# Spreading the Q/K/V projection of the next head pair over explicit ticks inside the attention loop of a hybrid encoder block

## The chip, the cores and the metric

The kernel runs on the 8 cores of one Trainium2 chip. Each core works on two of the 16 sequences of the batch, with all weights, and no data passes between cores. The time is that of the slowest core, in microseconds (us). Engines are TensorE (matmul, PE in the profile), ScalarE (ACT), VectorE (DVE), GpSimd (POOL) and SyncE (SP); the last two issue transfers here. Each engine works through its own instructions in program order and waits on semaphores.

## The reference

One encoder block: an adaLN-modulated RMS norm, an input projection whose columns feed an mLSTM branch, a forgetting-attention branch (FoX) and gates, an output projection, and a gated MLP with a short convolution. The change touches the FoX branch alone. Per sequence it has 16 heads of 64 columns and 2048 positions:

```
fq = rms_norm(fq.reshape(B, S, 16, 64), fox_q_norm_w)
fk = rms_norm(fk.reshape(B, S, 16, 64), fox_k_norm_w)
...
logits = einsum("bhqd,bhkd->bhqk", q, k) * scale + Fcum[query] - Fcum[key]
p = softmax(where(mask, logits, -inf))
out = einsum("bhqk,bhkd->bhqd", p, v)
```

`Fcum` is a cumulative sum of log forget gates over positions. The mask is causal.

## The kernel before

The program is written out by Python loops into one list of instructions for each engine. A helper notes for each operation which buffers it reads and writes and puts the semaphore waits in. The names stand for buffers: `bk0` to `bk7` are the eight PSUM banks, 128 x 512 fp32 each. A transfer waits for earlier writers and readers of the buffer that it names, so transfers into one buffer run one after another.

The FoX stage of a sequence goes over 8 pairs of heads. For each pair the projection makes `qaug`, `kaug` (for each head 64 rows of normed q or k, and further rows that carry the forget sums in three bf16 parts, the `NP` rows, and constants) and `vaug`. These are double-buffered by pair. The attention of a head, `fox_att`, has four groups of 512 queries with 4, 8, 12 and 16 blocks of 128 keys. For block i it issues the score matmul of block i + 2 (three score banks, `bk0` to `bk2`), the exponential of block i into `pT` (ScalarE), and the PV matmul of block i (TensorE, into `bk3` or `bk4`). The last four blocks of a group lie on the diagonal; they are 512, 384, 256 and 128 queries wide and have a mask matmul. At the end of a group VectorE takes the reciprocal of the softmax sums from the PV bank and multiplies (`rden`, `hfT`).

The projection of the next pair, `fox_proj_gen(p + 1)`, is a Python generator. It is resumed once after each key block (`next(gen, None)`), that is 40 times in a head and 80 times in a pair, and what it issues between two `yield`s falls between two blocks in every engine's program order. The call after block i of the pair, counted from 0 over both heads, is called call (or tick) i here. The last pair has no projection beside it, and that of the first pair runs before the attention.

The projection of a pair has 8 units (four 512-column parts of Q, then of K) and 4 V groups. A unit is: eight matmuls into bank 5 or 6 (by turns); Square to `sq` (ScalarE); one matmul with block-diagonal ones into `bk7`; Ln and Exp to `rs` (ScalarE); and two scalings on VectorE, one for each head, that read the unit's bank and write `qaug` or `kaug`. The matmuls of the next unit but one write the same bank and so wait for these scalings. A V group is 32 matmuls of 128 columns into bank 5 or 6 and two ScalarE copies into `vaug`. At the end twelve row transfers from SP put the `NP` rows into `kaug` and `qaug`.

Of the kernel before, what the change touches and what calls it, by code (L numbers as in the profile page):

```python
# [9 lines left out]
AF = mybir.ActivationFunctionType  # L10
ALU = mybir.AluOpType
# [6 lines left out]
KC = 8  # L18
FF = 2816
NF = 22  # L20
EPS = 1e-6
# [122 lines left out]
def build_program(nseq=2, stop_after=99, dbg=None, fox_limit=99):  # L144
# [25 lines left out]
    out = nc.dram_tensor("out", [2, S, D], F32, kind="ExternalOutput").ap()  # L170
# [12 lines left out]
    with contextlib.ExitStack() as st0:  # L183
        P = Prog(nc, st0)
# [7 lines left out]
        bk = [st0.enter_context(nc.psum_tensor(f"bk{i}", [128, 512], F32)) for i in range(8)]  # L192
        BK = [f"bk{i}" for i in range(8)]
# [4 lines left out]
        def I(name, *a, **kw):  # L198
            return lambda e: getattr(e, name)(*a, **kw)  # L199

        def mm(out_ap, pairs, reads, writes):
            n = len(pairs)
            fns = []
            for i, (l, r) in enumerate(pairs):
                fns.append(I("matmul", out_ap, lhsT=l, rhs=r, start=(i == 0), stop=(i == n - 1)))
            P.op("pe", fns, reads, writes)

        def act(out_ap, in_ap, func, reads, writes, bias=None, scale=None, accum_out=None):
            kw = {}
            if bias is not None:  # L210
                kw["bias"] = bias
            if scale is not None:
                kw["scale"] = scale
            if accum_out is not None:
                kw["accum_out"] = accum_out
            P.op("act", I("activation", out=out_ap, in_=in_ap, func=func, **kw), reads, writes)
# [5 lines left out]
        bdones = SB(st0, "bdones", [128, 128], BF16)  # L222
# [10 lines left out]
        for i4 in range(4):  # L233
            P.op("pool", I("tensor_copy", out=mask4[:, i4 * 128:(i4 + 1) * 128], in_=mask01[:]), ["mask01"], ["mask4"])
        P.op("pool", I("tensor_scalar", out=maskb[:], in0=mask01[:], scalar1=-1.0, scalar2=30000.0,
                                               op0=ALU.add, op1=ALU.mult), ["mask01"], ["maskb"])
# [16 lines left out]
        fqw_s = SB(st0, "fqw_s", [128, 1], F32)  # L253
        fkw_s = SB(st0, "fkw_s", [128, 1], F32)
# [6 lines left out]
        hT = SB(st0, "hT", [128, KC, S], BF16)  # L261
# [8 lines left out]
        with contextlib.ExitStack() as st:  # L270
# [24 lines left out]
            for b in range(2):  # L295
                P.op("dve", I("scalar_tensor_tensor", out=a1[:, :, b], in0=adaT[:, 8:16, b], scalar=1.0, in1=n1w[:],
                                                                  op0=ALU.add, op1=ALU.mult), ["adaT", "n1w"], ["a1"])
                P.op("dve", I("scalar_tensor_tensor", out=a2[:, :, b], in0=adaT[:, 32:40, b], scalar=1.0, in1=n2w[:],
                                                                  op0=ALU.add, op1=ALU.mult), ["adaT", "n2w"], ["a2"])
            for i in range(4):  # L300
                P.op("dve", I("tensor_tensor", out=grow[:, i * 512:(i + 1) * 512], in0=bk[1 + i][0:2, :],
                                                           in1=bgate[:, i * 512:(i + 1) * 512], op=ALU.add),
# [49 lines left out]
        def hT_keys(t):  # L352
            return [f"hT{j}" for j in range(4 * t, 4 * t + 4)]

        for b in range(nseq):
# [57 lines left out]
            with contextlib.ExitStack() as st2:  # L413
# [7 lines left out]
                with contextlib.ExitStack() as st:  # L421
# [22 lines left out]
                    for h in range(4):  # L444
# [4 lines left out]
                        with contextlib.ExitStack() as sp:  # L449
# [23 lines left out]
                            pj = 0  # L473
                            for (wt, wkey, dst, dkey, scl) in ((wq, wqk, qT, "qT", 1.0 / 16), (wk, wkk, kT, "kT", 1.0)):
                                for c in range(2):
                                    for t in range(4):
                                        ts_ = slice(t * 512, (t + 1) * 512)
                                        pb = 4 + pj % 2
# [3 lines left out]
                            for j2 in range(NB // 2):  # L482
                                pb = 4 + pj % 2
                                pj += 1
                                for jj in range(2):
                                    j = j2 * 2 + jj
# [3 lines left out]
                            for g4 in range(4):  # L490
# [3 lines left out]
                                for jj in range(4):  # L494
                                    j = g4 * 4 + jj
# [14 lines left out]
                            for g4 in range(4):  # L510
                                gs = slice(g4 * 512, (g4 + 1) * 512)
                                fns = []
                                for jj in range(4):
                                    j = g4 * 4 + jj
# [20 lines left out]
                        with contextlib.ExitStack() as sl:  # L535
# [9 lines left out]
                            for j in range(NB):  # L545
                                s2 = j % 2
# [6 lines left out]
                                for c in range(2):  # L553
                                    ub = 4 + s2 * 2 + c
                                    P.op("dve", I("scalar_tensor_tensor", out=Cf[:, c, :], in0=Cf[:, c, :], scalar=sta[:, DCY, j:j + 1], in1=bk[ub][:, 0:257],
                                                                                                 op0=ALU.mult, op1=ALU.add), [f"Cf{c}", "staD", BK[ub]], [f"Cf{c}"])
# [18 lines left out]
                            for j in range(NB):  # L575
                                s2 = j % 2
# [13 lines left out]
                NP_ = SB(st3b, "NP", [20, 3, S], BF16)  # L590
                gates(False, True, NP_=NP_)

                with contextlib.ExitStack() as st:
                    qaug = [[SB(st, f"qaug{s}{i}", [128, S], BF16) for i in range(2)] for s in range(2)]
                    kaug = [[SB(st, f"kaug{s}{i}", [128, S], BF16) for i in range(2)] for s in range(2)]
                    vaug = [SB(st, f"vaug{s}", [128, NB, 192], BF16) for s in range(2)]
# [4 lines left out]
                    def ld_f(p):  # L601
                        i = p % 2
                        P.dma("pool", wq2_[i][:], w_in_v[:, :, O_FQ + 128 * p:O_FQ + 128 * p + 128], f"ld_wq2{i}", (), [f"wq2{i}"])
                        P.dma("pool", wk2_[i][:], w_in_v[:, :, O_FK + 128 * p:O_FK + 128 * p + 128], f"ld_wk2{i}", (), [f"wk2{i}"])
                        P.dma("pool", wv2_[i][:], w_in_v[:, :, O_FV + 128 * p:O_FV + 128 * p + 128], f"ld_wv2{i}", (), [f"wv2{i}"])
                    ld_f(0)
                    sq = [SB(st, f"sq{i}", [128, 512], BF16) for i in range(2)]
                    rs = [SB(st, f"rs{i}", [128, 512], F32) for i in range(2)]
# [9 lines left out]
                    cnt3 = {"sq": 0, "pj": 0}  # L618
# [4 lines left out]

                    def fox_proj_gen(p):
                        s_ = p % 2
                        lo = 0
                        wq2, wk2, wv2 = wq2_[p % 2], wk2_[p % 2], wv2_[p % 2]
                        if p + 1 < 8:
                            ld_f(p + 1)
                        for (wt, wkey, aug, akey, wcol) in ((wq2, f"wq2{p % 2}", qaug, "qaug", fqw_s), (wk2, f"wk2{p % 2}", kaug, "kaug", fkw_s)):  # L630
                            for t in range(4):
                                ts_ = slice(t * 512, (t + 1) * 512)
                                pb = 5 + cnt3["pj"] % 2
                                cnt3["pj"] += 1
                                i2 = cnt3["sq"] % 2
                                cnt3["sq"] += 1
                                mm(bk[pb][:], [(wt[:, k, lo:lo + 128], hT[:, k, ts_]) for k in range(KC)], [wkey] + hT_keys(t), [BK[pb]])
                                yield
                                yield
                                act(sq[i2][:], bk[pb][:], AF.Square, [BK[pb]], [f"sq{i2}"])  # L640
                                yield
                                mm(bk[7][:], [(bdones[:], sq[i2][:])], ["bdones", f"sq{i2}"], [BK[7]])
                                yield
                                act(rs[i2][:], bk[7][:], AF.Ln, [BK[7]], [f"rs{i2}"], bias=EPS, scale=1.0 / 64)
                                act(rs[i2][:], rs[i2][:], AF.Exp, [f"rs{i2}"], [f"rs{i2}"], scale=-0.5)
                                yield
                                for hh in range(2):
                                    pr = slice(hh * 64, hh * 64 + 64)
                                    P.op("dve", I("scalar_tensor_tensor", out=aug[s_][hh][0:64, ts_], in0=bk[pb][pr, :], scalar=wcol[pr, 0:1],
                                                  in1=rs[i2][pr, :], op0=ALU.mult, op1=ALU.mult),  # L650
                                         [BK[pb], f"rs{i2}", "fqw_s", "fkw_s"], [f"{akey}{s_}{hh}"])
                        for g4 in range(4):
                            pb = 5 + cnt3["pj"] % 2
                            cnt3["pj"] += 1
                            for jj in range(4):
                                j = g4 * 4 + jj
                                mm(bk[pb][:, jj * 128:(jj + 1) * 128], [(hT[:, k, j * 128:(j + 1) * 128], wv2[:, k, lo:lo + 128]) for k in range(KC)],
                                   [f"wv2{p % 2}", f"hT{j}"], [BK[pb]])
                            yield
                            yield  # L660
                            pv = bk[pb][:].rearrange("p (j c) -> p j c", c=128)
                            act(vaug[s_][:, g4 * 4:g4 * 4 + 4, 0:64], pv[:, :, 0:64], AF.Identity, [BK[pb]], [f"vaug{s_}"])
                            act(vaug[s_][:, g4 * 4:g4 * 4 + 4, 128:192], pv[:, :, 64:128], AF.Identity, [BK[pb]], [f"vaug{s_}"])
                        for hh in range(2):
                            h = 2 * p + hh
                            for r3 in range(3):
                                P.dma("sp", kaug[s_][hh][64 + r3:65 + r3, :], NP_[4 + h:5 + h, r3, :], f"ld_ka{s_}{hh}", ["NP"], [f"kaug{s_}{hh}"])
                                P.dma("sp", qaug[s_][hh][67 + r3:68 + r3, :], NP_[4 + h:5 + h, r3, :], f"ld_qa{s_}{hh}", ["NP"], [f"qaug{s_}{hh}"])

                    cnt_a = {"s": 0, "p": 0, "o": 0}  # L670

# [63 lines left out]
                with contextlib.ExitStack() as st:  # L735
# [5 lines left out]
                    for c in range(KC):  # L741
                        half, cl = c // 4, (c % 4) * 128
                        for t in range(4):
                            ts_ = slice(t * 512, (t + 1) * 512)
                            pb = n4 % 4
                            i2 = n4 % 2
# [4 lines left out]
                                                                                             in1=sg[i2][:], op0=ALU.mult, op1=ALU.mult),  # L751
# [204 lines left out]
```

How the kernel before makes its waits and increments, by code:

```python
    def _emit_waits(self, eng, deps):  # L69
        for k, v in deps.items():
            if self.waited[eng].get(k, 0) >= v:
                continue
            self.waited[eng][k] = v
            sem = self.sem[k]
            self.q[eng].append(lambda e, sem=sem, v=v: e.wait_ge(sem, v))
# [8 lines left out]
    def op(self, eng, fns, reads=(), writes=()):  # L84
        if not isinstance(fns, (list, tuple)):
            fns = [fns]
        self._emit_waits(eng, self._deps(eng, reads, writes))
        sem = self.sem[eng]
        self.cnt[eng] += 1
        n = self.cnt[eng]
        for f in fns[:-1]:
            self.q[eng].append(f)
        last = fns[-1]
        self.q[eng].append(lambda e, last=last, sem=sem: last(e).then_inc(sem, 1))
        self._mark(eng, n, reads, writes)
        return n
# [1 line left out]
    def dma(self, qeng, out, in_, semkey, reads=(), writes=()):  # L98
        self.dma_sem(semkey)
        self._emit_waits(qeng, self._deps(None, reads, writes))
        sem = self.sem[semkey]
        self.cnt[semkey] += 16
        v = self.cnt[semkey]
        self.q[qeng].append(lambda e, out=out, in_=in_, sem=sem: e.dma_start(out=out, in_=in_).then_inc(sem, 16))
        self._mark(semkey, v, reads, writes)
        return v
```

## Time and profile before

| | us |
|---|---|
| median of 2 runs | 5206.33 |
| lowest and highest of them | 5133.64, 5279.02 |
| the profiled execution | 5140.62 |
| its span on the slowest core (core 7) | 5139.0 |
| spans of the 8 cores | 5101.2 to 5139.0 |
| TensorE matmul busy | 3597.9 (70%) |
| VectorE busy | 2317.5 (45%) |
| ScalarE busy | 2208.7 (43%) |

The profile is of one execution, on its slowest core. The busy times are over the whole span, which has several stages; the FoX stage runs from about 817 to 1490 us for the first sequence and from about 3332 to 4005 us for the second. Matmul ends are modelled: a matmul of 512 columns shows 0.38 us though the next may start 0.215 us after it. The granted clock is a share of 2.4 GHz, 0.50 being the 1.2 GHz level.

### The profile page before, as it was taken

How to read it: one execution, taken by the hardware profiler on the slowest of the kernel's cores; microseconds unless marked ns; L12 is line 12 of the kernel's file. 1: busy time of each engine (PE TensorE's matmuls, PEld its weight loads, DVE VectorE, ACT ScalarE, POOL GpSimd, SP SyncE). 2: the span in 40 equal slices, each digit the busy share in tenths (PEclk: the TensorE clock that was granted, in tenths of full speed). 3: DMA queues.
4: the chain of work that ended last, by engine and by line, in shares of the span. 5: the costliest groups of instructions: out<-in, count | busy, mean ns of one | idle time of the engine just before them, and what ended most of it. 6: DMA issues, size and time to landing. Idle time of an engine off the chain costs nothing.

```text
span 5139.0 us, 63516 instructions; the slowest of 8 cores (5101.2 to 5139.0 us)
## 1 busy us (share of the span) xinstructions
PE 3597.9 (70%) x18368; PEld 1631.8 (32%) x18368; DVE 2317.5 (45%) x3126; ACT 2208.7 (43%) x4766; POOL 202.3 (4%) x245
## 2 busy tenths in 40 slices
PE   2566636777778954788756666477777798557878
PEld 1333313333333421333323333133333343223333
DVE  1333354545442243756633443444545333447474
ACT  1433434656551122636543443256656212247272
POOL 0000000000000000000000000000000000010000
PEclk7677769999999976999977666699999898779999
DMA  7311011010013225434232000201000331264342
GB/s 132 58 13 13 1 13 14 10 12 7 2 18 50 33 86 107 61 74 74 42 111 25 13 13 1 20 9 12 10 6 1 50 50 37 90 95 58 90 55 65
DMA packets 261317, 209.71 MB, mean 41 GB/s; under 512 B 75002, under 2 KB 230778, under 8 KB 260990
## 3 DMA queue, kind: packets, MB, share of 16 engines
q0 software_dynamic: 230464, 120.80, 19.0%
q1 hardware_dynamic: 30526, 84.85, 5.0%
q8 instruction: 169, 2.77, 0.2%
q14 instruction: 158, 1.29, 0.1%
HBM read 292.05 MB, written 33.55 MB: 63 GB/s over the span
## 4 chain that ended last, share of the span: by engine, by line
PE 46%; ACT 17%; DVE 16%; issue 14%; DMA 6%; ACTq 1%; DVEq 0%; POOL 0%; POOLq 0%; SPq 0%
PE bk L199 46%; ACT pT L199 6%; DVE cg L199 3%; DVE cv L199 3%; ACT cg L199 3%; DVE gT L199 2%; DMA wdn<-w_down 2%; ACT hT L199 2%; ACT Cb L199 1%; DMA wa<-w_ada 1%; DVE x L199 1%; DVE rden L199 1%; ACT rs L199 1%; DVE kaug L199 1%; DVE vwa L199 1%
## 5 line engine op out<-in xcount | busy, mean ns | idle before, releaser
L199 ACT ACTIVATE pT<-bk 128x512 bf16<-128x512 f32 (+3 forms) x1280 | 611.2, 533 | 191.0 <-PE bk L199 185.8
L199 PE MATMUL bk<-pT,vaug 128*128 128x512 bf16 (+3 forms) x1280 | 442.8, 346 | 296.0 <-ACT pT L199 261.6
L199 DVE RECIPROCAL rden<-bk 64x512 f32<-64x512 f32 x128 | 429.4, 3355 | 426.2 <-PE bk L199 426.1
L199 PE MATMUL bk<-hT,wug 128*128 128x512 bf16 x1408 | 338.9, 384 | 246.2 <-ACT cg L199 157.9
L199 PE MATMUL bk<-qaug,kaug 128*128 128x512 bf16 (+3 forms) x1280 | 406.1, 347 | 1.0 <-issue 0.2
L199 DVE SCALAR_TENSOR_TENSOR cg<-ug,convw,cg 128x512 f32<-128x512 f32 x352 | 264.6, 752 | 277.6 <-ACT cg L199 258.9
L199 PE MATMUL bk<-wdn,gT 128*128 128x512 bf16 x1408 | 312.8, 386 | 41.9 <-DVE gT L199 41.9
L199 PE MATMUL bk<-hT,wuv 128*128 128x512 bf16 x1408 | 335.6, 381 | 0.2 <-DMA wuv<-w_up 0.2
L199 PE MATMUL bk<-hT,wq 128*128 128x512 bf16 x1024 | 268.0, 420 | 95.0 <-DMA wq<-w_in 48.8
L199 PEld LDWEIGHTS bk<-pT,vaug 128*128 128x128 bf16 x1280 | 123.1, 96 | 628.9 <-issue 618.0
L199 PE MATMUL bk<-wv,hT 128*128 128x128 bf16 (+1 forms) x3072 | 281.3, 238 | 41.4 <-DVE kaug L199 3.2
L199 DVE SCALAR_TENSOR_TENSOR cv<-uv,convw,cv 128x512 f32<-128x512 f32 x352 | 263.4, 748 | 23.1 <-ACT cv L199 3.7
L199 PEld LDWEIGHTS bk<-hT,wug 128*128 128x128 bf16 x1408 | 128.2, 98 | 453.1 <-issue 324.6
L199 PEld LDWEIGHTS bk<-wv,hT 128*128 128x128 bf16 x3072 | 218.6, 98 | 106.2 <-issue 88.6
L199 PE MATMUL bk<-hT,wk 128*128 128x512 bf16 x1024 | 237.6, 384 | 1.0 <-DVE qaug L199 0.5
L199 ACT ACTIVATE cg<-bk,convb,convw 128x512 f32<-128x512 f32 x176 | 137.3, 780 | 195.6 <-DVE gT L199 195.6
L199 ACT ACTIVATE ug<-bk 128x512 f32<-128x512 f32 x176 | 105.5, 599 | 268.0 <-PE bk L199 256.0
L199 PEld LDWEIGHTS bk<-wdn,gT 128*128 128x128 bf16 x1408 | 139.5, 99 | 215.2 <-issue 54.8
L199 PE MATMUL bk<-vwa,ktm 128*128 128x257 bf16 x256 | 81.9, 400 | 179.7 <-DVE vwa L199 179.3
L199 PEld LDWEIGHTS bk<-hT,wuv 128*128 128x128 bf16 x1408 | 138.6, 99 | 170.2 <-issue 6.7
L199 ACT ACTIVATE sq<-bk 128x512 bf16<-128x512 f32 x128 | 76.5, 598 | 268.7 <-PE bk L199 268.7
L199 DVE COPY ktm<-bk 128x1024 bf16<-128x1024 bf16 x32 | 22.1, 692 | 371.3 <-PE bk L199 368.7
(168 smaller groups left out, 5361.6 us busy)
## 6 DMA issues: line engine op xcount, KB each, us to landing
wug<-w_up POOLq DMA_DIRECT2D x44, 512.0 KB, 6.1
wuv<-w_up POOLq DMA_DIRECT2D x44, 512.0 KB, 7.9
xs<-x SPq DMA_DIRECT2D x32, 512.0 KB, 3.6
xr<-x SPq DMA_DIRECT2D x32, 512.0 KB, 4.1
out<-x SPq DMA_DIRECT2D x32, 512.0 KB, 2.9
xq<-out SPq DMA_DIRECT2D x32, 512.0 KB, 4.3
out<-ot SPq DMA_DIRECT2D x32, 512.0 KB, 2.9
wa<-w_ada POOLq DMA_DIRECT2D x4, 3072.0 KB, 29.2
```

What stands on the lines that cost most here:

```text
L199: return lambda e: getattr(e, name)(*a, **kw)
```

## The change

The generator first gathers its pieces in a table by tick and then issues them tick by tick, with one `yield` after each. A unit's five pieces stand three ticks apart and units start seven ticks apart, so that two units overlap: the next unit's matmuls are issued before the Ln, Exp and scalings of this one. Before, a unit had all five pieces in five ticks (matmuls, nothing, Square, ones-matmul, Ln and Exp) with its scalings in the tick that starts the next unit, and a V group had two. The V groups now start at ticks 56, 63, 68 and 73, with their copies three ticks on. The last piece falls at tick 76 of 80; before, the generator ended at call 48. The twelve row transfers move from the end to tick 1. Banks and small buffers are now numbered from the unit, in the same turns as before. The core of the diff:

```diff
-                                mm(bk[pb][:], [(wt[:, k, lo:lo + 128], hT[:, k, ts_]) for k in range(KC)], [wkey] + hT_keys(t), [BK[pb]])
-                                yield
-                                yield
-                                act(sq[i2][:], bk[pb][:], AF.Square, [BK[pb]], [f"sq{i2}"])
-                                yield
-                                mm(bk[7][:], [(bdones[:], sq[i2][:])], ["bdones", f"sq{i2}"], [BK[7]])
-                                yield
-                                act(rs[i2][:], bk[7][:], AF.Ln, [BK[7]], [f"rs{i2}"], bias=EPS, scale=1.0 / 64)
-                                act(rs[i2][:], rs[i2][:], AF.Exp, [f"rs{i2}"], [f"rs{i2}"], scale=-0.5)
-                                yield
-                                for hh in range(2):
...
+                        sched = {}
+
+                        def at(tick, fn):
+                            sched.setdefault(tick, []).append(fn)
+                        u = 0
...
+                                pb = 5 + u % 2
+                                i2 = u % 2
+                                t0 = 7 * u
+
+                                def s0(wt=wt, wkey=wkey, ts_=ts_, pb=pb, t=t):
+                                    mm(bk[pb][:], [(wt[:, k, 0:128], hT[:, k, ts_]) for k in range(KC)], [wkey] + hT_keys(t), [BK[pb]])
+
+                                def s1(pb=pb, i2=i2):
+                                    act(sq[i2][:], bk[pb][:], AF.Square, [BK[pb]], [f"sq{i2}"])
+
+                                def s2(i2=i2):
+                                    mm(bk[7][:], [(bdones[:], sq[i2][:])], ["bdones", f"sq{i2}"], [BK[7]])
+
+                                def s3(i2=i2):
+                                    act(rs[i2][:], bk[7][:], AF.Ln, [BK[7]], [f"rs{i2}"], bias=EPS, scale=1.0 / 64)
+                                    act(rs[i2][:], rs[i2][:], AF.Exp, [f"rs{i2}"], [f"rs{i2}"], scale=-0.5)
+
+                                def s4(aug=aug, akey=akey, wcol=wcol, ts_=ts_, pb=pb, i2=i2):
+                                    for hh in range(2):
+                                        pr = slice(hh * 64, hh * 64 + 64)
+                                        P.op("dve", I("scalar_tensor_tensor", out=aug[s_][hh][0:64, ts_], in0=bk[pb][pr, :], scalar=wcol[pr, 0:1],
+                                                      in1=rs[i2][pr, :], op0=ALU.mult, op1=ALU.mult),
+                                             [BK[pb], f"rs{i2}", "fqw_s", "fkw_s"], [f"{akey}{s_}{hh}"])
+                                for si, fn in enumerate((s0, s1, s2, s3, s4)):
+                                    at(t0 + 3 * si, fn)
+                                u += 1
+                        for g4, t0 in enumerate((56, 63, 68, 73)):
+                            pb = 5 + g4 % 2
...
+                            at(t0, v0)
+                            at(t0 + 3, v1)
+
+                        def dmas():
...
+                        at(1, dmas)
+                        for tick in range(max(sched) + 1):
+                            for fn in sched.get(tick, ()):
+                                fn()
                             yield
```

`v0` issues the 32 matmuls of a V group and `v1` its two copies; `dmas` holds the twelve row transfers unchanged.

## Rows read from the trace of the kernel before

**Rows 1.** The page's chain that ended last, shares by engine.

```profile
PE 46%; ACT 17%; DVE 16%; issue 14%; DMA 6%; ACTq 1%; DVEq 0%; POOL 0%; POOLq 0%; SPq 0%
```

**Rows 2.** Busy time by stretch: PE, PEld, DVE, ACT, POOL, clock, DMA share, GB/s.

```profile
817.00:1490.00 673.00, 505.66 (x2944) 222.18 (x2942) 342.52 (x240) 412.91 (x866) 14.00 (x16) 0.98 0.08 8
```

**Rows 3.** Who waited for whom, 817 to 1490 us: total, times, longest.

```profile
PE bk L199 <- ACT pT L199: 130.7, 167, 1.9
...
ACT pT L199 <- PE bk L199: 93.7, 66, 4.1
```

**Rows 4.** Timeline, VectorE, reciprocals that end a head: start, duration, [idle before].

```profile
904.66 3.35 DVE L199 RECIPROCAL rden<-bk 64x512 f32<-64x512 f32 x1 [5.40 <-PE bk L199]
...
1435.53 3.35 DVE L199 RECIPROCAL rden<-bk 64x512 f32<-64x512 f32 x1 [5.12 <-PE bk L199]
...
1485.24 3.35 DVE L199 RECIPROCAL rden<-bk 64x512 f32<-64x512 f32 x1 [5.16 <-PE bk L199]
...
1082.84 3.35 DVE L199 RECIPROCAL rden<-bk 64x512 f32<-64x512 f32 x1 [5.07 <-PE bk L199]
...
1133.67 3.36 DVE L199 RECIPROCAL rden<-bk 64x512 f32<-64x512 f32 x1 [3.13 <-PE bk L199]
...
1169.66 3.35 DVE L199 RECIPROCAL rden<-bk 64x512 f32<-64x512 f32 x1 [5.12 <-PE bk L199]
```

**Rows 5.** Timeline, a group of twelve blocks without projection, and the next's first scores.

```profile
976.31 0.81 PE L199 MATMUL bk<-qaug,kaug 128*128 128x512 bf16 x3
...
976.79 6.16 ACT L199 ACTIVATE pT<-bk 128x512 bf16<-128x512 f32 x12 [1.22 <-PE bk L199]
...
977.64 0.38 PE L199 MATMUL bk<-pT,vaug 128*128 128x512 bf16 x1 [0.51 <-ACT pT L199]
...
983.50 0.81 PE L199 MATMUL bk<-qaug,kaug 128*128 128x512 bf16 x3
```

**Rows 6.** Timeline, one Q unit inside the attention.

```profile
923.65 0.60 ACT L199 ACTIVATE rs<-bk 128x512 f32<-128x512 f32 x1 [0.50 <-PE bk L199]
...
924.34 0.63 ACT L199 ACTIVATE rs<-rs 128x512 f32<-128x512 f32 x1
924.88 1.56 ACT L199 ACTIVATE pT<-bk 128x512 bf16<-128x512 f32 x3
...
925.71 0.38 PE L199 MATMUL bk<-pT,vaug 128*128 128x512 bf16 x1 [1.56 <-ACT pT L199]
...
925.92 1.89 PE L199 MATMUL bk<-hT,wq 128*128 128x512 bf16 x8
...
927.91 0.60 ACT L199 ACTIVATE sq<-bk 128x512 bf16<-128x512 f32 x1 [1.47 <-PE bk L199]
```

**Rows 7.** Timeline, a reciprocal, the scalings behind it, and V groups.

```profile
957.12 3.36 DVE L199 RECIPROCAL rden<-bk 64x512 f32<-64x512 f32 x1 [3.13 <-PE bk L199]
...
961.30 1.53 DVE L199 SCALAR_TENSOR_TENSOR kaug<-bk,fkw_s,rs 64x512 bf16<-64x512 f32 x2
...
962.98 1.36 PE L199 MATMUL bk<-wv,hT 128*128 128x128 bf16 x16 [0.21 <-DVE kaug L199]
...
970.85 2.88 PE L199 MATMUL bk<-wv,hT 128*128 128x128 bf16 x32
```

**Rows 8.** Busy time of a 5 us stretch; timeline rows in it and from 1837.

```profile
945.00:950.00 5.00, 4.96 (x14) 1.66 (x14) 0.93 (x2) 1.84 (x5) 0.00 (x0) 0.66 0.00 0
...
945.27 3.52 PE L199 MATMUL bk<-hT,wk 128*128 128x512 bf16 x8
...
1837.21 1.01 PE L199 MATMUL bk<-ident_bf,xnb 128*128 128x128 bf16 x8 [5.33 <-ACT hT L199]
1838.01 6.01 PE L199 MATMUL bk<-wot,mgT 128*128 128x512 bf16 x16
```

**Rows 9.** Timeline, the row transfers of the first projection, first and last.

```profile
808.34 0.60 SPq L104 DMA_DIRECT2D kaug<-NP  x1
...
818.38 0.50 SPq L104 DMA_DIRECT2D qaug<-NP  x1
```

More of the change, by code:

```diff
@@ L625, in fox_proj_gen @@
                         s_ = p % 2
-                        lo = 0
                         wq2, wk2, wv2 = wq2_[p % 2], wk2_[p % 2], wv2_[p % 2]
@@ L632, in fox_proj_gen @@
                                 ts_ = slice(t * 512, (t + 1) * 512)
[L633 to L636, printed above, removed]
-                                mm(bk[pb][:], [(wt[:, k, lo:lo + 128], hT[:, k, ts_]) for k in range(KC)], [wkey] + hT_keys(t), [BK[pb]])
-                                yield
-                                yield
-                                act(sq[i2][:], bk[pb][:], AF.Square, [BK[pb]], [f"sq{i2}"])
@@ L641, in fox_proj_gen @@
-                                yield
-                                mm(bk[7][:], [(bdones[:], sq[i2][:])], ["bdones", f"sq{i2}"], [BK[7]])
-                                yield
-                                act(rs[i2][:], bk[7][:], AF.Ln, [BK[7]], [f"rs{i2}"], bias=EPS, scale=1.0 / 64)
-                                act(rs[i2][:], rs[i2][:], AF.Exp, [f"rs{i2}"], [f"rs{i2}"], scale=-0.5)
-                                yield
-                                for hh in range(2):
[L648 to L658, printed above, removed]
-                            yield
[L660 to L668, printed above, removed]
+                                pb = 5 + u % 2
+                                i2 = u % 2
@@ new lines, in fox_proj_gen, with v0, v1 @@
+                                for si, fn in enumerate((s0, s1, s2, s3, s4)):
[3 more added lines that the diff above has]
+                            pb = 5 + g4 % 2
+                            def v0(g4=g4, pb=pb):
+                                for jj in range(4):
+                                    j = g4 * 4 + jj
+                                    mm(bk[pb][:, jj * 128:(jj + 1) * 128], [(hT[:, k, j * 128:(j + 1) * 128], wv2[:, k, 0:128]) for k in range(KC)],
+                                       [f"wv2{p % 2}", f"hT{j}"], [BK[pb]])
+                            def v1(g4=g4, pb=pb):
+                                pv = bk[pb][:].rearrange("p (j c) -> p j c", c=128)
+                                act(vaug[s_][:, g4 * 4:g4 * 4 + 4, 0:64], pv[:, :, 0:64], AF.Identity, [BK[pb]], [f"vaug{s_}"])
+                                act(vaug[s_][:, g4 * 4:g4 * 4 + 4, 128:192], pv[:, :, 64:128], AF.Identity, [BK[pb]], [f"vaug{s_}"])
+                            at(t0, v0)
+                            at(t0 + 3, v1)
@@ new lines, in dmas @@
+                        def dmas():
+                            for hh in range(2):
+                                h = 2 * p + hh
+                                for r3 in range(3):
+                                    P.dma("sp", kaug[s_][hh][64 + r3:65 + r3, :], NP_[4 + h:5 + h, r3, :], f"ld_ka{s_}{hh}", ["NP"], [f"kaug{s_}{hh}"])
+                                    P.dma("sp", qaug[s_][hh][67 + r3:68 + r3, :], NP_[4 + h:5 + h, r3, :], f"ld_qa{s_}{hh}", ["NP"], [f"qaug{s_}{hh}"])
+                        at(1, dmas)
```

## The prediction

> **What bounds the kernel now.** I read the page's chain first: TensorE holds 46% of it, ScalarE 17%, VectorE 16%, "issue" 14% [rows 1]. That is an average over stages, so I went to the attention stage alone, which runs twice: in the first stretch of 673 us (the second is like it) TensorE is busy 506, ScalarE 413, VectorE 342, at a granted clock of 0.98 of the 2.4 GHz level [rows 2]. No engine is full. The engine's waits say why: 130.7 us of TensorE's idle time there was ended by an exponential (pT), 93.7 us of ScalarE's by a matmul before an exponential [rows 3]. It is a handshake in program order between two engines.
>
> The ends of the attention groups give the price of a pair of heads. Each group ends with a reciprocal on VectorE, so its start marks the end. Six pairs with a projection inside, between the first two rows, take 88.5 us each (the second sequence repeats it); the last pair, with none, 49.7 [rows 4]. A projection thus costs 38.8 us a pair, and there are 14 in all. One pair without half-clock stretches takes 86.8: 50.8 in its first head, where all of Q and K is projected, 36.0 in the second [rows 4].
>
> **The steady part, by walking the queues.** I place each instruction at the latest of: its engine free, its operand ready. Prices from rows: 512-column matmuls 0.215 us apart, so eight projection matmuls (M8) take 1.72 (1.89 in the row, whose last one shows 0.38) [rows 6]; score start to exponential start 0.48, exponentials 0.52 apart, exponential start to its PV matmul 0.85 [rows 5]; Square 0.5 (0.60 long, overlapped like the exponentials), Ln to Exp 0.69, Exp to the next exponential 0.54 [rows 6]. Checked on one group of before, the walk meets the rows within 0.1 us: Ln at 3.04 after the group's start, M8 at 5.3.
>
> Before, one Q/K unit takes 5 calls. Ln and Exp stand on ScalarE ahead of the exponential that TensorE needs, so TensorE idles 1.56 us; then M8 runs while ScalarE has two scores in hand and idles 1.47 us until Square [rows 6]. Three units, from M8 at 925.92 to M8 at 945.27, take 6.45 each with a group end between [rows 6, 8]; I take 6.35 without it. Two more calls without work cost 2 x 0.52, so 7 calls cost 7.4.
>
> After, a unit is spread over 7 calls, and Ln and Exp of the unit before stand under M8. From the PV of call 0: M8 0.2 to 1.94; exponentials 1 and 2 up to 0.7, Ln and Exp to 1.94; score 3 at 1.94, exponential 3 at 2.42, Square 2.94, exponentials 4 to 7 at 3.45, 3.97, 4.49, 5.01; the PV of call 7 waits behind the block-diagonal matmul until 5.95. So 5.95 in place of 7.4: 8 units save **11.6 us a pair**.
>
> **V groups.** 32 matmuls keep TensorE 2.7 us (2.88 in the row, with the last one's modelled end) [rows 7]. Before they stand 2 calls apart, TensorE always full: 3.9 us (962.98 to 970.85 for two), 2.9 over two plain calls [rows 7]. After they stand 5 calls apart: the group ends at 2.92, exponential 3 starts 3.40, the two copies 3.92, exponentials 4 and 5 follow at 4.68 and 5.20, PV 5 at 6.05. That is 3.4 over five plain calls: four groups **lose 2.2**.
>
> **The new waits: where the gain goes.** A group's end puts a 3.36 us reciprocal and a product on VectorE, in order. A unit's two scaling operations (0.75 each) emitted just after it start 4.18 us after the reciprocal and end at 5.71; the row shows TensorE going on 0.15 later, at 5.86, with 0.21 us of wait on them left [rows 7]. They also free the PSUM bank that the next unit but one writes. Before, that M8 came five calls after them, and in this row a V group of 2.7 us lay in between. After, M8 of unit u+2 comes at call 7u+14 and the scaling of unit u at 7u+12: two calls of slack. Head 0's groups end after calls 3, 11, 23, 39, head 1's after 43, 51, 63, 79. So:
> - scaling at 12, group end after 11: M8 of unit 2 is at the head of TensorE's queue 2.5 us after the reciprocal's start and waits to 5.86: 3.4 us;
> - scaling at 26, group end after 23: M8 of unit 4 at 28 waits 1.85;
> - scaling at 40, group end after 39: M8 of unit 6 at 42, in a group of four calls, waits 3.5;
> - scaling at 47, group end after 43: M8 of unit 7 waits 0.3;
> - scaling at 54, group end after 51: the first V group at 56 waits 1.85.
>
> Behind each of these stand every later score and PV in TensorE's queue, and ScalarE has at most the two or three exponentials already scored. Together **10.9 us lost**.
>
> Terms on the clean pair: 86.8 - 11.6 + 2.2 + 10.9 = 88.3. A walk through all eight groups gives 4.7 + 7.1 + 13.9 + 15.9 in head 0 (41.6 for 50.8) and 8.0 + 8.0 + 15.7 + 16.6 in head 1 (48.3 for 36.0), together 89.9. I take the walk; the terms miss group tails, where ScalarE's queue is too short to cover Ln, Exp or a copy. Ends for this: 88.3 and 91.4 (0.2 us more per group; a plain group of twelve walked came out 0.2 short of its 7.2 [rows 5]).
>
> **The clock.** The 88.5 mean is 1.7 above the clean pair because of half-clock stretches: after a TensorE wait like that of 1.56 us one M8 took 3.52 us, in a 5 us window granted 0.66 [rows 6, 8]. Of 70 such waits of 1.5 to 1.85 us in both sequences 9 ended so, 1.6 us each. After a wait of 5.33 us, in the output projection, 16 matmuls took 6.01 us where 3.6 is full speed, a loss of 2.4 [rows 8]. The changed kernel takes away most waits of 1.6 us and makes two of 3.4 and two of 1.85 a pair. A 3.4 us wait may thus cost 0 to 1.7 (one M8 at the 1.2 GHz level); I take 1.2, nearer to the 5.33 us row, and 0.4 a pair for the rest: 2.8. The Trainium skill (TensorE: Matmul & The Clock Gate, section Why this matters for your kernels) says to leave no idle gaps between matmul bursts, since they drop the array to its lower clock; no trace here shows a gap of 3.4 us in this stage. By that rule the two long waits cost 1.7 each, a pair 1.0 us more than I take, 5214 in all.
>
> **At no cost.** The twelve row loads are emitted at call 1 in place of the end. They run one after another, 0.6 to 1.1 us apart (808.34 to 818.38, each pair waiting on the one before) [rows 9]. SP has nothing else in this stage and runs ahead: the first head's six can go as soon as that head's scores two pairs earlier are done, the second head's at the pair's start. Six take about 7 us; the first scaling starts 16 us into the pair. If the cover failed, VectorE would wait up to 12 us there; I see nothing that would do it. POOL's weight loads for a slot wait for its last reader, now call 73 instead of 46, and are needed a whole pair later. The first projection, before the attention, keeps its order on every engine, and its early part waits for VectorE's fills anyway.
>
> **The sum.** Per pair 89.9 + 2.8 = 92.7 against 88.5: 4.2 more, 14 pairs, 59 us. The profiled execution took 5140.6 us (span 5139.0 and 1.6 around it); it lies 66 us under the median of the two runs shown and 7 above the lower, and the forecast is for executions like it: **5200 us**, 1.1% more. Change within 2% (103 us, 7.3 us a pair) is about what a measurement of this kernel can't tell from none.
>
> **Rivals.**
> - *Every new wait drops the clock* (slower). Place: the four waits of a pair on a scaled bank. Price: 1.7 us after each long wait, 1.6 after each of the two of 1.85, and 0.7 in the V part, whose matmuls pause for exponentials: 89.9 + 7.3 = 97.2, with the walk's upper end 98.7. That is +8.7 to +10.2 a pair, 5262 to 5283. It decides from 95.8 on, about all four waits. For: the 5.33 us row. Against: 61 of 70 short waits cost nothing. Chance 0.17.
> - *The bank waits don't bind* (faster). If TensorE reaches M8 of units 2, 4 and 6 over 5 us after the reciprocal, the scaling is done. Walked without the waits a pair takes 79.5, 9.0 less: 5015. For: the chain of waits before shows VectorE nowhere as a large releaser of TensorE. Against: 0.21 us already shows with a V group as cover [rows 7]. Chance 0.10.
> - *Gain and waits cancel*: terms' end 88.3 and no clock loss, 5138, anywhere from 5115 to 5160. Chance 0.18.
> - The forecast, 5160 to 5255: chance 0.55.
>
> The range 5115 to 5255 leaves out the faster rival and most of the slower one. Faster by over 2%: 0.10; within: 0.72; slower: 0.18.
>
> **What would show it.** Right: a pair of about 92 us; head 0 near 42 and head 1 near 49; M8 of units 2 and 6 released by "DVE qaug" or "DVE kaug" after 3 us and more; the 1.56 us waits before M8 and the 1.47 us before Square gone; granted clock under 0.98. Wrong: no wait of TensorE on scaling, then 5015; or head 1 at 36 us, which would mean that I priced the spread V groups wrongly. A reciprocal much shorter than 3.36 us in the new order would take the forecast with it.

## The result: 1.3% slower

| | before | changed |
|---|---|---|
| median, all runs | 5218.41 us (10 runs) | 5218.09 us (11 runs) |
| lowest | 5133.06 | 5202.64 |
| profiled execution | 5140.62 | 5241.53 |

The ratio of the changed kernel to the kernel before is **1.0133**, 95% interval 1.0099 to 1.0166. About half the runs of either kernel had the cores of one die, or of both, at a lower clock; the ratio leaves them out (5 runs before, of 5133 to 5174 us, and 6 of the changed kernel, of 5203 to 5218, remain), while the medians hold them, which is why the medians look equal.

First the same views as before, for the attention stage of the first sequence. The page's chain by engine, then busy time in the stretch (PE, PEld, DVE, ACT, POOL, clock, DMA share, GB/s) and who waited for whom from 817 to 1540 us (total, times, longest):

```profile
PE 48%; DVE 20%; issue 12%; ACT 12%; DMA 5%; DVEq 1%; POOL 0%; ACTq 0%; POOLq 0%; SPq 0%
```

```profile
817.00:1490.00 673.00, 500.27 (x2838) 216.48 (x2837) 322.37 (x230) 391.65 (x818) 13.99 (x16) 0.95 0.07 8
```

```profile
ACT pT L199 <- PE bk L199: 270.0, 145, 8.2
...
PE bk L199 <- ACT pT L199: 74.1, 141, 1.4
PE bk L199 <- DVE kaug L199: 38.0, 18, 3.6
PE bk L199 <- DVE qaug L199: 35.4, 14, 3.6
```

TensorE's wait on exponentials has fallen from 130.7 to 74.1 us [rows 3]: the overlap does its work. In its place stand 73.4 us of TensorE waiting for VectorE's scalings, 10.5 a pair, and ScalarE, which hangs behind TensorE, waits 270.0 where it waited 93.7. VectorE has gone from 16% to 20% of the chain [rows 1] with not one instruction more (3126 in both). The granted clock has fallen from 0.98 to 0.95 [rows 2].

The pair and its heads, on VectorE's timeline (reciprocals that end a head: start, duration, idle before):

```profile
911.38 3.35 DVE L199 RECIPROCAL rden<-bk 64x512 f32<-64x512 f32 x1 [15.37 <-PE bk L199]
...
1096.55 3.35 DVE L199 RECIPROCAL rden<-bk 64x512 f32<-64x512 f32 x1 [15.31 <-PE bk L199]
...
1138.88 3.36 DVE L199 RECIPROCAL rden<-bk 64x512 f32<-64x512 f32 x1 [8.01 <-PE bk L199]
...
1188.71 3.35 DVE L199 RECIPROCAL rden<-bk 64x512 f32<-64x512 f32 x1 [15.31 <-PE bk L199]
...
1470.06 3.35 DVE L199 RECIPROCAL rden<-bk 64x512 f32<-64x512 f32 x1 [14.96 <-PE bk L199]
...
1519.50 3.35 DVE L199 RECIPROCAL rden<-bk 64x512 f32<-64x512 f32 x1 [5.14 <-PE bk L199]
```

From 911.38 to 1470.06 are six pairs of 93.1 us, for 88.5 [rows 4]; in the second sequence they take 93.9. In the pair between, head 0 takes 42.3 (1096.55 to 1138.88) for 50.8 and head 1 takes 49.8 for 36.0. The last pair, without projection, still takes 49.4.

One wait from close by (timeline; in brackets the idle time before and who ended it):

```profile
1103.94 1.89 PE L199 MATMUL bk<-hT,wq 128*128 128x512 bf16 x8
1104.43 0.59 ACT L199 ACTIVATE rs<-bk 128x512 f32<-128x512 f32 x1
1105.12 0.63 ACT L199 ACTIVATE rs<-rs 128x512 f32<-128x512 f32 x1
...
1107.71 3.36 DVE L199 RECIPROCAL rden<-bk 64x512 f32<-64x512 f32 x1 [2.29 <-PE bk L199]
...
1111.18 0.68 DVE L199 TENSOR_TENSOR hfT<-bk,rden 64x512 bf16<-64x512 f32 x1
...
1111.90 3.09 DVE L199 SCALAR_TENSOR_TENSOR qaug<-bk,fqw_s,rs 64x512 bf16<-64x512 f32 x4
1113.57 3.38 PE L199 MATMUL bk<-hT,wq 128*128 128x512 bf16 x8 [3.25 <-DVE qaug L199]
...
1117.26 0.60 ACT L199 ACTIVATE pT<-bk 128x512 bf16<-128x512 f32 x1 [5.20 <-PE bk L199]
```

The first three lines are the gain: Ln and Exp of one unit now run under the eight matmuls of the next, where before they stood ahead of them [rows 6]. The rest is the price. The reciprocal starts at 1107.71; the scalings, whose last operand was ready at 1105.75, start 4.19 us after it, behind it in the queue; the matmuls of unit 2, which want the same bank, start 5.86 us after the reciprocal, the very figure of [rows 7], and now with 3.25 us of it uncovered. ScalarE then stands for 5.20 us. The eight matmuls take 3.38 us for 1.89, since the clock has dropped to its 1.2 GHz level; the stretch around them (same columns as above):

```profile
1113.00:1118.00 5.00, 4.43 (x13) 1.49 (x13) 1.92 (x3) 0.74 (x2) 0.00 (x0) 0.66 0.00 0
```

Of the 101 us that the profiled span is longer, 77 have arisen by the end of the second attention stage (4078.46 against 4001.16 for the last reciprocal). The other 24 come in the feed-forward part behind it, which the change doesn't touch: this core takes 1161.5 us from there to the end at a granted clock of 0.82, for 1137.8 us at 0.91 before. On cores 0 to 3 the last reciprocal comes 57 to 69 us later than before.

### The profile page after: what moved, and what is told of

Same layout as the page of the kernel before. It is cut to its first block, busy times and chain, and to the rows that moved or that the text cites. A ratio compares the mean times of both kernels' runs of the same rounds, so it can differ in the third digit from the quotient of the medians.

```text
span 5240.0 us, 63184 instructions; the slowest of 8 cores (5164.3 to 5240.0 us)
## 1 busy us (share of the span) xinstructions
PE 3737.5 (71%) x18368; PEld 1661.2 (32%) x18368; DVE 2317.4 (44%) x3126; ACT 2211.8 (42%) x4766; POOL 202.3 (4%) x245
## 4 chain that ended last, share of the span: by engine, by line
PE 48%; DVE 20%; issue 12%; ACT 12%; DMA 5%; DVEq 1%; POOL 0%; ACTq 0%; POOLq 0%; SPq 0%
PE bk L199 48%; DVE rden L199 4%; DVE cg L199 3%; ACT pT L199 3%; DVE cv L199 3%; ACT cg L199 2%; DVE gT L199 2%; DMA wdn<-w_down 2%; DVE kaug L199 2%; ACT hT L199 1%; ACT Cb L199 1%; DMA wa<-w_ada 1%; DVE qaug L199 1%; DVE x L199 1%; DVE vwa L199 1%
## 5 line engine op out<-in xcount | busy, mean ns | idle before, releaser
L199 ACT ACTIVATE pT<-bk 128x512 bf16<-128x512 f32 (+3 forms) x1280 | 629.1, 539 | 561.3 <-PE bk L199 548.1
L199 PE MATMUL bk<-hT,wug 128*128 128x512 bf16 x1408 | 370.1, 411 | 194.3 <-ACT cg L199 100.4
L199 PE MATMUL bk<-qaug,kaug 128*128 128x512 bf16 (+3 forms) x1280 | 418.4, 357 | 0.0
L199 PE MATMUL bk<-hT,wq 128*128 128x512 bf16 x1024 | 282.1, 436 | 139.1 <-DVE qaug L199 92.2
L199 PE MATMUL bk<-wdn,gT 128*128 128x512 bf16 x1408 | 343.6, 413 | 40.8 <-DVE gT L199 40.8
L199 PE MATMUL bk<-hT,wuv 128*128 128x512 bf16 x1408 | 366.5, 408 | 0.6 <-DMA wuv<-w_up 0.6
L199 PE MATMUL bk<-hT,wk 128*128 128x512 bf16 x1024 | 254.1, 403 | 76.3 <-DVE kaug L199 51.3
L199 PEld LDWEIGHTS bk<-hT,wq 128*128 128x128 bf16 x1024 | 108.7, 108 | 286.1 <-issue 203.0
```

## The experiments

My theory: the overlap saves what the walk says, and the loss comes from TensorE's waits on scalings queued behind a group-end reciprocal, with the half clock that follows. Rivals: the spread V groups, the spreading as such, the moved row loads, the clock alone. A pair is a sixth of the time from the first to the seventh head-1 end of a sequence. For the two controls it is read on cores 7 and 3, where the granted clock from 817 to 1400 us was 0.98 (0.85 and 0.87 on the slowest cores).

| run | edit | us a pair, 1st sequence | time or ratio |
|---|---|---|---|
| changed kernel | | 93.1 | 1.0133 |
| row_loads_at_end | loads at tick 77 | 94.8 | 5216.6 us |
| tight_v_groups | V at 56, 63, 65, 67 | 91.1 | 5170.5 us |
| three_to_two_ticks | pieces 2 ticks apart | 85.7 | 0.9935 (0.9884 to 0.9986) |
| scale_one_tick_earlier_again | scalings at 7u+11 | 82.8 | 0.985 (0.9804 to 0.9895) |
| spread_no_reciprocal | copy for reciprocal | 81.3 | 5029.6 us |
| late_reciprocal_only | reciprocals later | 85.3 | 5090.3 us |
| late_reciprocal_tight_v_again | three edits | 77.0 | 0.9676 (0.9647 to 0.9704) |
| before_no_reciprocal | copy, in the kernel before | 87.8 | |
| before_late_reciprocal | later, in the kernel before | 88.6 | |

**Scalings one tick earlier.**

```diff
-                                    at(t0 + 3 * si, fn)
+                                    at(t0 + (0, 3, 6, 9, 11)[si], fn)
```

> The changed kernel with one number altered: the two scalings of a unit one tick earlier (tick 7u+11 in place of 7u+12), so that those of units 0 and 4 fall before the reciprocal at a group's end (after ticks 11 and 39) and not behind it. Theory (the gain of the overlap is eaten by TensorE's waits on scalings queued behind reciprocals): the two waits of 3.3 to 3.6 us a pair go, with the half-clock matmuls after them; the two of 1.75 stay, since the scalings of units 2 and 6 still lie behind a reciprocal. A pair takes 83.8 us (81 to 86) in place of 93.1; 14 pairs save 130 us against the changed kernel, about 65 us or 1.3% less than the kernel before. Rival (the loss is the spread V groups and the longer schedule as such, the waits only move): a pair stays within 1.5 us of 93.1 and other waits take the place of these two. Second rival (the clock alone): the pair falls by the 3 us of half-clock matmuls only, to 90.

In the first of these, cores 4 and 5 took 83.1 us a pair at a granted clock of 0.99 from 817 to 1400 us, and the slowest core 88.3 at 0.86; the numbers below are those of the second.

> The same kernel as in the run named scale_one_tick_earlier, for a profile without a lowered clock: a pair 83 us (81 to 85), two waits of 1.75 us a pair on scalings left and none of 3 us, time 5055 to 5075 us, ratio 0.985 to 0.989.

A pair takes 82.8 us (expected 83), the ratio, from two of its runs, is 0.985, the lowest time 5063.5. TensorE's waits from 817 to 1400 us:

```profile
PE bk L199 <- ACT pT L199: 71.1, 137, 1.4
PE bk L199 <- DVE kaug L199: 13.3, 13, 1.8
PE bk L199 <- DVE qaug L199: 12.3, 7, 1.8
```

The waits of over 3 us are gone and nothing has taken their place; those of 1.75 us are left, as expected. One tick, that is which of two VectorE instructions is first in the list, turns 1.3% slower into 1.5% faster. The rival of the spread schedule as such falls here, and the clock alone falls too: it could have given back about 4 us of the 10.3 (see the clock, below).

**The row loads back at the end.** One number, `at(77, dmas)`.

> The changed kernel with the twelve row loads put back to the end (tick 77 in place of tick 1). Theory: the move of the loads costs and gives nothing; a pair stays at 93.1 us within 0.4, the time within 0.3% of the changed kernel. Rival (the early loads make VectorE's first scalings wait, or the late ones made the next pair's scores wait): a pair changes by more than 1 us and the first wait of 3.3 us shortens or a wait of TensorE on a transfer appears.

A pair takes 94.8 us, 1.7 above the changed kernel's first sequence and 0.9 above its second; I had expected 0.4. The long waits are there (3.25 and 3.41 us), no matmul waits on a transfer, and the granted clock between 817 and 1360 us is 0.92 for 0.95. So the move isn't what cost time. Nor is there a new wait in the difference: over all cores and both sequences the shortest instance of each of a pair's eight groups adds up to 90.3 us here and to 90.5 in the changed kernel. Most of it lies in the first group, whose eight matmuls ran at the half clock in 52 of 96 pairs, for 21 of 96. Why they did so more often isn't shown.

**The reciprocal left out.** In both kernels `reciprocal` becomes `tensor_copy`, 0.69 us for 3.36.

> The changed kernel with the 64x512 reciprocal at a group's end replaced by a plain copy of the same shape, so the softmax division is left out (the product multiplies by the sum). It frees some 2.6 us of VectorE per group and nothing else. Theory: all five waits of a pair on scalings vanish, the granted clock of the stage goes back to 0.98 or more, and a pair takes 79 to 82 us in place of 93.1. Rival (the waits come from the scalings' own place two ticks ahead of the matmuls, whatever stands before them): waits of 1 us or more stay, a pair over 86. Rival (spreading itself costs): a pair stays over 88.

> Control: the kernel before with the same plain copy in place of the reciprocal (the softmax division left out). Theory: VectorE is off the path there, so a pair stays at 88.5 us within 1 (the 0.2 us wait of one V group goes, half-clock stretches may fall otherwise). Rival (VectorE's queue bounded the kernel before too, so a copy helps both alike): a pair falls by 4 us or more.

The changed kernel falls from 93.1 to 81.3 us a pair, the kernel before from 88.5 to 87.8 (second sequence 86.9 for 88.4). The same 2.7 us taken from VectorE eight times a pair is worth 12 us a pair in one order and 1 in the other. So the reciprocal is no load that VectorE can't carry; it hurts only where something soon needed stands behind it. The expected clock of 0.98 came too. What I missed is a rest of waits, from 817 to 1400 us:

```profile
PE bk L199 <- ACT pT L199: 73.0, 140, 1.5
PE bk L199 <- DVE kaug L199: 6.4, 7, 0.9
PE bk L199 <- DVE qaug L199: 4.5, 7, 0.9
```

Even behind a copy and a product the scalings come up to 0.9 us late, twice a pair.

**Pieces two ticks apart.** `at(t0 + 2 * si, fn)`: more slack for the bank, less cover for Ln and Exp.

> The changed kernel with a unit's five pieces two ticks apart in place of three; units still start seven ticks apart. The scalings fall six ticks ahead of the matmuls that need their bank in place of two, and Ln and Exp fall one tick ahead of the next unit's matmuls, no longer under them. Theory: no wait of TensorE on scalings over 0.5 us, but the exponential's wait ahead of the matmuls (about 1.2 to 1.6 us a unit) is back; by the walk a period of seven ticks takes 6.9 us in place of 5.95 (before: 7.4), a pair 86.5 us (85 to 88.5), 14 pairs 92 us less than the changed kernel and 20 to 30 us less than the kernel before, ratio 0.995. Rival (the loss is the spread V groups and the longer schedule): a pair stays at 91 or more.

A pair takes 85.7 us (expected 86.5), ratio 0.9935, granted clock 1.00 between 817 and 1360 us. TensorE waits only on exponentials there, 119.2 us from 817 to 1400, where the kernel before had 124.0 and the changed one 62.2. Three starts of a unit on TensorE's timeline:

```profile
1001.11 1.89 PE L199 MATMUL bk<-hT,wq 128*128 128x512 bf16 x8
...
1007.75 0.32 PE L199 MATMUL bk<-pT,vaug 128*128 128x384 bf16 x1 [1.05 <-ACT pT L199]
...
1007.91 1.89 PE L199 MATMUL bk<-hT,wq 128*128 128x512 bf16 x8
...
1014.95 1.89 PE L199 MATMUL bk<-hT,wk 128*128 128x512 bf16 x8
```

They are 6.80 and 7.04 us apart; the walk said 6.9. The wait on the exponential that Ln and Exp push back is there again, about 1.05 us, and no wait on a scaling. This version keeps the spread V groups and the long schedule and is still a little faster than the kernel before, so neither of them is the main loss.

**Tight V groups.**

```diff
-                        for g4, t0 in enumerate((56, 63, 68, 73)):
+                        for g4, t0 in enumerate((56, 63, 65, 67)):
...
-                            at(t0 + 3, v1)
+                            at(t0 + 2, v1)
```

> The changed kernel with the V groups at ticks 56, 63, 65 and 67 in place of 56, 63, 68 and 73, and their copies two ticks on in place of three. Theory (a V group spread over five ticks costs 0.55 us more than over two, the waits on scalings are the larger part): a pair takes 91.4 us (90.5 to 92.2) in place of 93.1, the two long waits unchanged. Rival (head 1, 13 us longer than before, is long because the V groups are spread): a pair falls by 5 us or more.

91.1 us a pair (expected 91.4), in one execution: the spread V groups cost about 2.0, not the 13.8 that head 1 grew by. Head 1 is longer mainly since two of the eight units have moved into it from head 0, and with them come two of the four waits.

**Reciprocals later, alone.** The reciprocal and product of a group become a function that runs after the third block of the next group:

```diff
+                                if i == 2 and late:
+                                    late.pop()()
...
+                            if g == 3:
+                                fin()
+                            else:
+                                late.append(fin)
```

> The changed kernel with nothing altered but the place of the reciprocals: for all groups but a head's last they are issued after the third block of the next group, as in the tight version; scalings stay at tick 7u+12, V groups at 56, 63, 68, 73. Theory, by the queue order of VectorE: the scalings of units 0, 2 and 6 now stand ahead of a reciprocal, those of unit 4 (tick 40) still behind that of head 0's last group. So of the four waits only one is left, 3.6 us at the M8 of unit 6, once in a pair, and a pair takes 85 us (83.5 to 86.5). Rival (reciprocals delay whatever comes, wherever they stand): waits of 1 us or more at other units too, a pair over 89.

> Control: the kernel before with the reciprocals placed late in the same way and nothing else. Theory: no matmul waited for a scaling there, so a pair stays at 88.4 us within 1 and the time within 0.4% of the kernel before. Rival (late reciprocals help by themselves, for example by freeing the PV bank or the group's start): a pair falls by 3 us or more.

85.3 us (expected 85), and TensorE's waits on VectorE from 817 to 1400 us are of one kind:

```profile
PE bk L199 <- DVE kaug L199: 25.4, 9, 3.6
```

Of qaug there is no such line any more: that was units 2 and 4. The one of unit 6, 3.6 us, is left, as the queue order said. In the kernel before the same edit does nothing (88.6, expected 88.4). What counts is which scaling stands behind which reciprocal, not the reciprocal's place as such.

**All three edits.** Scalings at 7u+11, tight V groups, late reciprocals.

> The version that the theory asks for: the changed kernel with scalings at tick 7u+11, V groups at 56, 63, 65, 67 with copies two ticks on, and the reciprocal and product of a group (the last group of a head excepted) issued after the third block of the next group, so that no scaling that is soon needed stands behind one. Theory: no wait of TensorE on scalings over 0.5 us, granted clock of the stage 0.98 or more, a pair 78.5 us (77 to 81), 14 pairs 140 us less than the kernel before: ratio 0.973 (0.967 to 0.980). Rival (the waits move to the PV bank, whose reciprocal now comes later, or to another bank): a wait of TensorE on hfT of 1 us or more in each pair, a pair over 84.

> The same kernel as in the run named late_reciprocal_tight_v, timed again beside the kernel before, for an interval that the first timing lacked: a pair 76.8 us, 14 pairs 164 us less than the kernel before, ratio 0.967 to 0.970. If the gain were a property of that one chip's first runs, the ratio would lie above 0.98.

The first timing, with 4967.4 us as its lowest, has no interval; the second gave a ratio of **0.9676** (0.9647 to 0.9704). A pair takes 76.8 and 77.0 us, at or just under the lower end of the 77 to 81 expected. From the second's timeline, the first and the seventh pair's end; then TensorE's waits from 817 to 1400 us, and a stretch of busy time:

```profile
893.95 3.35 DVE L199 RECIPROCAL rden<-bk 64x512 f32<-64x512 f32 x1 [13.70 <-PE bk L199]
...
1355.76 3.35 DVE L199 RECIPROCAL rden<-bk 64x512 f32<-64x512 f32 x1 [14.03 <-PE bk L199]
```

```profile
PE bk L199 <- ACT pT L199: 67.1, 134, 1.1
PE bk L199 <- PE bk L199: 0.6, 3, 0.2
```

```profile
817.00:1360.00 543.00, 454.49 (x2762) 206.34 (x2759) 310.44 (x225) 381.87 (x793) 13.99 (x16) 0.99 0.10 9
```

No wait on VectorE is left, and none on hfT came. TensorE is busy 84% of the stretch, where the kernel before had 75% and the changed one 74%.

## Why the mechanism held, and the sum stood on the wrong base

**The overlap.** Priced at 11.6 us a pair. It was not measured by itself; two sums put it near 10. With the waits removed, the tight V groups, late reciprocals and the clock nearly whole, a pair is 77.0, 9.8 under the clean pair of [rows 4]. And the changed pair at full clock, 89.5 (below), is that clean pair, 86.8, plus 2.0 for the V groups and 10.5 for the waits, less 9.8. So the term was about 1.8 too large.

**The waits.** Four were forecast at 3.4, 1.85, 3.5 and 1.85 us with a fifth of 0.3, 10.9 a pair. The trace has 3.25, 1.75, 3.59 and 1.75 and a fifth of 0.16 or none, 10.5 a pair. Two experiments that move scalings or reciprocals across each other took away just the waits that the queue order named.

**The V groups.** 2.2 forecast, about 2.0 measured.

**The walk.** Groups without a clock drop came within 0.4 us: 4.4 and 6.8 for the forecast 4.7 and 7.1, 15.6 for 15.9, 8.3 for 8.0. The last two of head 1 are together 32.3 for 32.3, but that is partly luck: they are 12.9 and 19.4 where the walk had 15.7 and 16.6. For the whole pair one of the second sequence serves, in which one group of eight matmuls alone ran slow:

```profile
3746.67 3.35 DVE L199 RECIPROCAL rden<-bk 64x512 f32<-64x512 f32 x1 [15.35 <-PE bk L199]
...
3793.41 3.19 PE L199 MATMUL bk<-hT,wk 128*128 128x512 bf16 x8 [3.59 <-DVE kaug L199]
...
3837.51 3.35 DVE L199 RECIPROCAL rden<-bk 64x512 f32<-64x512 f32 x1 [15.40 <-PE bk L199]
```

It takes 90.8 us with 3.19 for 1.89, so about 89.5 at full clock, for 89.9 by the walk. The term sum, 88.3, would have been the worse choice.

**The clock.** This term was mis-sized. Against 89.5 it is about 3.6 us a pair in the first sequence and 4.4 in the second, for 2.8. The long waits are not what I missed: in the two sequences 25 of 28 waits of 3.0 to 3.6 us were followed by matmuls at the half clock, at 3.0 to 3.6 us for 1.89, which is 1.3 a wait on the mean for the 1.2 that I took. I missed the rest, put at 0.4 a pair and about 1.3 in the trace:

```profile
1129.17 1.89 PE L199 MATMUL bk<-hT,wk 128*128 128x512 bf16 x8 [1.75 <-DVE qaug L199]
...
1283.85 3.57 PE L199 MATMUL bk<-hT,wq 128*128 128x512 bf16 x8
...
1442.65 3.59 PE L199 MATMUL bk<-wv,hT 128*128 128x128 bf16 x32 [1.75 <-DVE kaug L199]
```

After the 1.75 us waits of unit 4 the eight matmuls ran at full speed 14 times of 14 (first line). After those of the first V group (one of them 1.57 us) 8 of 14 ran partly slow, 3.5 to 3.7 us for 2.87 (last line). And in 4 of 14 pairs the first unit's eight matmuls ran at the half clock though TensorE had waited for nothing longer than 0.7 us in the 15 us ahead (middle line); no run shows why. So the rival in which all four waits drop the clock came in part, and the pair took 93.1 and 93.9 for 92.7. The Trainium skill's advice that I weighed (TensorE: Matmul & The Clock Gate, section Why this matters for your kernels) is to leave no idle gaps between matmul bursts. The trace agrees with it for the long waits, 25 of 28.

**The sum: the step that failed.** 59 us were forecast for 14 pairs; the pairs' own lengths give 7 x 4.6 + 7 x 5.5 = 71, and 1.33% of 5140 is 68. As a share, 1.15% was forecast, inside the interval. What failed is the base of the sum: I set the 59 us on the profiled execution's 5140.6, 66 us under the median shown for the kernel before, though the time of the changed kernel is read against that median. So 5200 stands 0.1% *under* 5206.33, and reads as no change for a kernel that is 1.3% slower. Set on the median it would have been 5265. The measured median, 5218.09, lies near 5200 by luck: the median of the kernel before is 5218.41. The runs that the ratio compares average 5142.9 us before and 5211.2 changed, so against a base like 5140.6 the error is 9 us, 68 for 59. A forecast for a kernel with such a spread belongs in a ratio first, and the base should be named beside it.

**The other rivals.** That the bank waits don't bind (5015) fell with the first trace; it is nearly what the kernel gives once the reciprocal is a copy, 5029.6 us. That gain and waits cancel would have needed a whole clock: 89.5 a pair would have given 5155.

## What to carry to other kernels

An engine that is busy 48% of a stage can still bound a kernel by the order of its list: before spreading work over a hand-written schedule, write for each engine what the new neighbours in its queue are, and ask of the longest instruction what stands behind it and who needs that within its length. Slack belongs in the same table as overlap: three ticks of distance hid Ln and Exp and left two ticks for the bank, while one tick less for one piece kept the first and took away the two longest waits on the second. When a change shows no gain, look for the waits that it removed and for those that it made; here both were about as large as each other, and the second kind could be moved away.

## What the runs showed of the hardware

A wait of TensorE of 3.0 to 3.6 us was followed by the 1.2 GHz level in 25 of 28 cases. One of 1.75 us (in one case 1.57) was followed by it in 0 of 14 before eight 512-column matmuls, and 32 matmuls of 128 columns ran partly at it in 8 of 14; one of 1.5 to 1.85 us in the kernel before in 9 of 70. It also came with no wait over 0.7 us ahead, at 4 of 14 pair starts. The 64x512 reciprocal from PSUM takes 3.36 us, a copy of the same shape 0.69: nearly five times, on an engine whose other work in this stage is under 1 us an instruction.
